# One decoder layer on one core: convolution, SiLU and latent norms placed beside the in-projection, late loads behind the first barrier, and the inverse's second half made by a transpose

**Profile.** How to read it: one execution, slowest core, us unless ns; L and a number is a source line. 1 busy time by engine, 2 the same in 40 slices (tenths; PEclk the granted TensorE clock), 3 DMA queues, 4 the chain that set the end, 5 groups by cost and what they waited for, 6 DMA issues and landing times. The chain is left out here.

```text
span 1743.0 us, 31107 instructions
## 1 busy us (share of the span) xinstructions
PE 1561.1 (90%) x10945; PEld 1295.2 (74%) x10945; DVE 809.7 (46%) x1552; ACT 625.9 (36%) x1634; POOL 64.9 (4%) x77
## 2 busy tenths in 40 slices
PE   2999677629999999999999988999788999998999
PEld 1599434408989898989989875434434999998998
DVE  2311577775555564655555551333566222224221
ACT  3022233444555555545554540000214233334121
POOL 0000000031000000000000000000000000000000
PEclk8999886869999999999999998999889999998999
DMA  7022000022213131313222208044103323331331
GB/s 238 0 73 72 16 0 1 11 68 62 80 44 94 43 92 47 94 43 85 58 67 69 55 1 312 8 139 177 46 1 99 92 78 96 96 96 41 90 108 51
DMA packets 190622, 128.29 MB, mean 74 GB/s; under 512 B 49240, under 2 KB 175953, under 8 KB 190468
## 3 DMA queue, kind: packets, MB, share of 16 engines
q1 hardware_dynamic: 190476, 126.52, 25.3%
HBM read 120.20 MB, written 6.37 MB: 73 GB/s over the span
## 5 line engine op out<-in xcount | busy, mean ns | idle before, releaser
L1683 DVE TENSOR_REDUCE arena<-arena 128x4 f32<-128x512 f32 x256 | 175.5, 686 | 193.3 <-ACT arena L1526 192.8
L1343 PE MATMUL bank<-wka,turned 128*128 128x260 f32 x1536 | 251.3, 300 | 4.1 <-DVE turned L1673 1.1
L1343 PE MATMUL bank<-wkb,turned 128*128 128x256 f32 x1536 | 237.3, 291 | 0.0
L1343 PEld LDWEIGHTS bank<-wka,turned 128*128 128x128 f32 x1536 | 202.9, 192 | 10.9 <-DVE turned L1673 8.7
L1343 PEld LDWEIGHTS bank<-wkb,turned 128*128 128x128 f32 x1536 | 202.3, 191 | 0.0
L2276 PE MATMUL bank<-h_high,ffn_high 128*128 128x260 f32 x704 | 142.5, 284 | 3.0 <-DVE h_low L2334 3.0
L2276 PE MATMUL bank<-h_low,ffn_high 128*128 128x260 f32 x704 | 142.7, 284 | 0.0
L2276 PE MATMUL bank<-h_high,ffn_low 128*128 128x260 f32 x704 | 142.1, 284 | 0.0
L1511 ACT ACTIVATE turned<-bank 128x256 fp32r<-128x256 f32 x257 | 98.1, 382 | 109.8 <-PE bank L1326 109.7
L1526 ACT ACTIVATE arena<-bank 128x256 f32<-128x256 f32 x256 | 98.2, 383 | 97.5 <-PE bank L1343 97.5
L1523 ACT ACTIVATE arena<-bank 128x256 f32<-128x256 f32 x256 | 98.3, 384 | 84.1 <-PE bank L1343 81.3
(11 more groups left out here) (409 smaller groups left out, 2542.9 us busy)
## 6 DMA issues: line engine op xcount, KB each, us to landing
arena<-in_cache_mla_ckv SPq DMA_DIRECT2D x256, 128.0 KB, 2.1
arena<-in_ffn_w_gate SPq DMA_DIRECT2D x22, 512.0 KB, 4.0
arena<-in_ffn_w_up SPq DMA_DIRECT2D x22, 512.0 KB, 5.2
arena<-in_ffn_w_down SPq DMA_DIRECT2D x16, 704.0 KB, 4.9
arena<-in_w_in SPq DMA_DIRECT2D x16, 512.0 KB, 3.9
arena<-in_cache_mla_kpe SPq DMA_DIRECT2D x256, 32.0 KB, 1.8
arena<-in_x_prompt SPq DMA_DIRECT2D x8, 512.0 KB, 6.3
arena<-in_w_mix_out SPq DMA_DIRECT2D x2, 2048.0 KB, 11.2
```

Source lines behind the costliest of these rows:

```text
L1343: last = nc.tensor.matmul(dst, t[:, (2 * part + k) * P:(2 * part + k + 1) * P], w4[:, wpart, k, cl], start=(m == 0), stop=(m == len(SPLIT) ...
L1683: nc.vector.tensor_reduce(ssq[r][:, n, :], square[n % 2].rearrange("p (h w) -> p h w", h=H), AX, ALU.add).then_inc(p_r, 1)
```

**Old kernel.**

| What | Value |
|---|---|
| Median of 3 runs | 1748.48 us |
| Profiled execution, its own time | 1744.74 us |
| Its span in the trace | 1743.0 us |
| Mean granted clock of TensorE, share of 2.4 GHz | 0.942 |
| Busy share: TensorE, DVE, ACT, POOL | 90%, 46%, 36%, 4% |

**Computes.**

```python
h = rms_norm(x, norm_mix_g)
qkv, gz, b, a, q_a, kv_a = jnp.split(h @ w_in, IN_SPLITS, axis=-1)   # 1536, 512, 4, 4, 384, 320 columns
conv = sum(qkv_ext[:, i:i + t] * w[i] for i in range(4)); conv = silu(conv)   # per channel, 4 taps
q, k = l2_norm(q), l2_norm(k); gates g, beta from a, b
# gated DeltaNet, chunk by chunk (here 4 chunks of 128 tokens, 4 heads):
t_mat = inverse(I + a_mat)        # 128x128 lower triangular, per chunk and head
# latent attention: c = rms_norm(kv_a[:256]) * gain, k_pe = rope(rms_norm(kv_a[256:]) * gain)
# queries from rms_norm(q_a) @ w_q_b; causal attention over 512 tokens; 8 sample rows over 32 cached pages each
x = x + concat(y_gdn, y_mla) @ w_mix_out; x = x + memory attention; x = x + swiglu(x)
```

**Modification.**

- The nineteen late loads move out of stage 1 into the block of stage 2 (`late_loads`), behind a new first load, that of the convolution's weights.
- Offsets in the arena are laid out anew, so that the convolution's output and the scratch of the first norms fit into stage 2. `hT`'s low part is written in three pieces (3, 1 and 4 of 8 blocks, behind the tails of tiles 1, 2 and 3) where it was two (5 and 3, tiles 1 and 2). The q/k/v rows at the end of the sequence are kept apart (`last3`), since stage 3's `A_Q` now lies over `qkv`.
- Squares, inverse norms, scaling and rope of q_a and kv_a move from stage 3 to stage 2, between the tails and the evacuations. The convolution's taps and its SiLU move there too, the taps on DVE two blocks at a time behind every second low part, first tap and SiLU on ACT between evacuations. ACT's and DVE's loops there are written out.
- `beside=Convolution` leaves the attention; the SiLU of the convolved blocks leaves the features.
- In the page loop the transpose of X is no longer updated by its own product: TensorE transposes the updated X in slot `sd + 2` and DVE copies it. `g_x[n + 1]` is raised behind the first subtraction; TensorE waits for the copy (`g_xte`) in the next level's slot `sm`.

```diff
-    A_HT = 0
-    A_X = 4160
-    A_XN = 9280
-    A_RING = 11328
-    A_TAILW = 15424
+    A_TAILW = 0
+    A_X = 6144
+    A_RING = 11864
+    A_HT = 15960
+    A_SQ1 = A_HT
+    A_ROT1 = A_SQ1 + 3520
...
+    A_Q = A_QKV
+    A_QAT = A_QKV + 3840
+    A_CT = 6144
...
+    def late_loads(sp):
...
+    LOW_AT = (0, 3, 4, KD)
+    h_low = [rounded(f"h_low{n}", at_, (LOW_AT[n + 1] - LOW_AT[n]) * TA)
+             for n, at_ in enumerate((A_X + KD * TA, A_HT + KD * TA, A_RH + 4096))]
     ring_low = [rounded(f"ring_low{s}", A_RING + 1024 * s, KD * P) for s in range(4)]
...
+
+            sp.dma_start(cw48, io["gdn_conv_w"].rearrange("o w (c p) -> (o w c) p", p=P)).then_inc(conv_in, 16)
+            late_loads(sp)
+            with sp.Fori(1, 4) as i:
...
+                if n == len(TAILS) - 3:
+                    pe.wait_ge(conv_in, 16)
+                    nc.tensor.transpose(bank[7][:, 0:TAPS * NCC], cw48, ident[0:TAPS * NCC, 0:TAPS * NCC]).then_inc(conv_turned, 1)
+            pe.wait_ge(tp_free, len(TAILS))
+            pe.wait_ge(h_split, 3)
+            pe.wait_ge(conv_chain, 1)
+
...
+            act.wait_ge(tp_free, len(TAILS))
+            for v, (src, w) in zip(sq_first, ((qa, QL), (kv[:, :, 0:KL], KL), (kv[:, :, KL:KL + RO], RO))):
+                nc.scalar.activation(v, src, ACT.Square).then_inc(s3_sq, 1)
+            inverse_norms(act, Steps(act, sem("s2_act")), (0, 1, 2))
+
+            def silu(pair):
+                act.wait_ge(conv_chain, 6 * pair + 7)
+                for c in (2 * pair, 2 * pair + 1):
+                    nc.scalar.activation(cv(c), cv(c), ACT.Silu)
+
+            for i in range(3):
+                for s in range(4):
+                    c = i * 4 + s
+                    evacuate(i, s, qkv[:, c, 3:3 + T], qkvs[:, c, :])
+                    if s:
+                        split_high(i + 1, s - 1)
+                    act.wait_ge(pj_free, 4 + c + 1)
+                    nc.scalar.activation(cv(c), chunks(qkv[:, c, 0:T]), ACT.Copy, scale=cw[:, 0, c:c + 1]).then_inc(conv_first, 1)
...
+                    if s % 2 and c > 2:
+                        silu(c // 2 - 1)
+                split_high(i + 1, 3)
+            silu(NCC // 2 - 1)
+            for s in range(4):
+                evacuate(3, s, zraw[:, s, 0:T], zraw[:, s, T:TA])
...
+                    k0, k1 = LOW_AT[t - 1], LOW_AT[t]
+                    nc.vector.tensor_tensor(h_low[t - 1][:], hT.rearrange("p k n -> p (k n)")[:, k0 * TA:k1 * TA],
+                                            h_high[:, k0 * TA:k1 * TA].bitcast(F32), ALU.subtract).then_inc(h_split, 1)
+                if n == len(TAILS) - 2:
+                    dve.wait_ge(conv_turned, 1)
+                    nc.vector.tensor_copy(cw, b3(7, TAPS, NCC)).then_inc(conv_chain, 1)
...
+            def convolve(pair):
+                for m in range(6 * pair, 6 * pair + 6):
+                    c, t = CONV_STEPS[m]
+                    dve.wait_ge(conv_chain, max(m, 1))
+                    if t == 1:
+                        dve.wait_ge(conv_first, c + 1)
+                    nc.vector.scalar_tensor_tensor(cv(c), chunks(qkv[:, c, t:t + T]), cw[:, t, c:c + 1], cv(c),
+                                                   ALU.mult, ALU.add).then_inc(conv_chain, 1)
+
...
+            dve.wait_ge(small_in, SMALL_IN)
+            for n in range(3):
+                dve.wait_ge(s3_sq, n + 1)
+                nc.vector.tensor_reduce(sums3[n], sq_first[n], AX, ALU.add).then_inc(s3_ss, 1)
+            divide(dve, 0, qa).then_inc(s3_qa, 1)
+            st(divide(dve, 1, kv[:, :, 0:KL]))
+            st(nc.vector.tensor_tensor(kv[:, :, 0:KL], kv[:, :, 0:KL], row(r_kv, P, NTA, KL), ALU.mult))
+            st(divide(dve, 2, kv[:, :, KL:KL + RO]))
+            st(nc.vector.tensor_tensor(kv[:, :, KL:KL + RO], kv[:, :, KL:KL + RO], row(r_kr, P, NTA, RO), ALU.mult))
+            rope(st, rot1, kv[:, :, KL:KL + RO].unsqueeze(2), 1, angles(C_COS, 1), angles(C_SIN, 1)).then_inc(s3_c, 1)
+            for i in range(1, 4):
+                for s in range(4):
+                    split_low(i, s)
+                    if s % 2:
+                        convolve(2 * (i - 1) + s // 2)
+            dve.wait_ge(conv_chain, len(CONV_STEPS) + 1)
+            nc.vector.tensor_copy(last3, qkv[:, :, T:T + TAPS - 1])
...
-                    if beside:
-                        beside.step(dve, n, n_items + 2)
...
             nc.scalar.activation(zS[:], zraw, ACT.Silu).then_inc(f_sil, 1)
-            act.wait_ge(conv_done, 1)
-            for c in range(NCC):
-                nc.scalar.activation(cv(c), cv(c), ACT.Silu).then_inc(f_sil, 1)
...
-                dve.wait_ge(f_sil, c + 2)
                 nc.vector.tensor_tensor(chunks(sqr[c]), cv(c), cv(c), ALU.mult).then_inc(f_ss, 1)
...
+                        if n:
+                            pe.wait_ge(g_xte, c * (LEVELS - 2) + n)
                         for h in range(H):
...
                         pe.wait_ge(g_me[n], c + 1)
                         for h in range(H):
                             last = nc.tensor.matmul(G0[:, h * CH:(h + 1) * CH], xx[:, H + h, :], mlev[:, h, :], start=True, stop=True)
-                        if n < LEVELS - 2:
-                            for h in range(H):
-                                last = nc.tensor.matmul(G1[:, h * CH:(h + 1) * CH], mlev[:, h, :], xx[:, H + h, :], start=True, stop=True)
                         last.then_inc(g_d, 1)
+                    if slot == sd + 2 and n < LEVELS - 2:
+                        constant_wait(pe)
+                        pe.wait_ge(g_x[n + 1], c + 1)
+                        for h in range(H):
+                            last = nc.tensor.transpose(G1[:, h * CH:(h + 1) * CH], xx[:, h, :], ident)
+                        last.then_inc(g_xt, 1)
                 if slot == S_W:
...
                         dve.wait_ge(g_x[n], c + 1)
-                        last = nc.vector.tensor_tensor(xx[:, 0:H, :], xx[:, 0:H, :], heads(G0[:]), ALU.subtract)
-                        if not whole:
-                            last.then_inc(g_x[n + 1], 1)
-                    if slot == sd + 1 and whole:
-                        nc.vector.tensor_tensor(xx[:, H:2 * H, :], xx[:, H:2 * H, :], heads(G1[:]), ALU.subtract).then_inc(g_x[n + 1], 1)
+                        nc.vector.tensor_tensor(xx[:, 0:H, :], xx[:, 0:H, :], heads(G0[:]), ALU.subtract).then_inc(g_x[n + 1], 1)
+                    if slot == sd + 2 and whole:
+                        dve.wait_ge(g_xt, c * (LEVELS - 2) + (n + 1))
+                        nc.vector.tensor_copy(xx[:, H:2 * H, :], heads(G1[:])).then_inc(g_xte, 1)
```

More of the change, by code:

```diff
@@ L414, in row_part, with chunks, cv @@
             return part3(h_high)[:, k, cols]
-        lo = k * TA if k < K_CUT else (k - K_CUT) * TA
-        return h_low[int(k >= K_CUT)][:, lo + cols.start:lo + cols.stop]
+        n = sum(k >= a for a in LOW_AT[1:-1])
+        lo = (k - LOW_AT[n]) * TA
+        return h_low[n][:, lo + cols.start:lo + cols.stop]
+    A_CV, A_S4 = 0, 10500
+    cvn = at(A_CV, NCH, NCC, CH)
+    cb = cvn[:, 0, :, :]
+    def chunks(v):
+        return v.rearrange("p (n w) -> p n w", n=NCH)
+    def cv(c):
+        return cvn[:, :, c, :]
@@ new lines, in build_in @@
+    qnT = at(A_QNT, H, TA)
+    qpT = at(A_QPT, H, TA, p=RO)
+    knT = at(A_KNT, H, T)
+    vP = at(A_V, NT, H * HD)
+    kpT = at(A_QA, T, p=RO)
+    wkT = at(A_WKT, H * 2, P)
+    scr = at(A_SQ, 3840)
+    rot = at(A_ROT, 2560)
+    scr1, rot1 = at(A_SQ1, 3520), at(A_ROT1, 640)
+    stats = sb("stats", [P, 128])
+    wqb = at(A_WQB, 3, 768)
+    s3_ss, s3_rs = sem("s3_summed"), sem("s3_rstd")
+    s3_qa, s3_c, s3_t, s3_e = sem("s3_qa_ready"), sem("s3_c_ready"), sem("s3_turned"), sem("s3_evacuated")
@@ new lines, in build_in, with inverse_norms, divide @@
+    NORMS = [NTA, NTA, NTA, NTA * H, NTA * H, NTA * H]
+    WIDTH = [QL, KL, RO, HD, RO, HD]
+    def inverse_norms(act, st, norms):
+        for n in norms:
+            m, w = NORMS[n], WIDTH[n]
+            act.wait_ge(s3_ss, n + 1)
+            st(nc.scalar.activation(sums3[n], sums3[n], ACT.Ln, scale=1.0 / w, bias=eps[:]))
+        for n in norms:
+            nc.scalar.activation(sums3[n], sums3[n], ACT.Exp, scale=-0.5).then_inc(s3_rs, 1)
+    def divide(dve, n, v):
+        m, w = NORMS[n], WIDTH[n]
+        dve.wait_ge(s3_rs, n + 1)
+        return nc.vector.tensor_tensor(v, v, col(sums3[n], P, m, w), ALU.mult)
@@ new lines, in rope @@
+    def rope(st, scratch, v, m, cos, sin):
+        x1, x2 = v[:, :, :, 0:HALF], v[:, :, :, HALF:RO]
+        a, b, c, d = (scratch[:, n * NTA * m * HALF:(n + 1) * NTA * m * HALF].rearrange("p (t m w) -> p t m w", t=NTA, m=m) for n in range(4))
+        st(nc.vector.tensor_tensor(a, x1, cos, ALU.mult))
+        st(nc.vector.tensor_tensor(b, x2, sin, ALU.mult))
+        st(nc.vector.tensor_tensor(c, x2, cos, ALU.mult))
+        st(nc.vector.tensor_tensor(d, x1, sin, ALU.mult))
```

(44 more changed lines are left out.)

135 lines of the change are left out of this document (37 added, 98 removed).

**Predicted.** The prediction took TensorE, busy for 90% of the span, to bound the kernel, so only removing its work or waits pays. Its terms summed to -56.1 us, from 1744.74 to 1688.6, median 1692, range 1680 to 1706.

**Outcome.** The edit saved 3.4% of the run time.

The changed kernel takes 1687.52 us (median of 4 runs, 1684.68 to 1689.45) beside 1748.34 for the kernel before (4 runs, 1747.36 to 1750.80): ratio 0.9656, 95% interval 0.9630 to 0.9682, 60.8 us less. I had forecast 56.3 less by the same medians. The profiled execution took 1684.68 us, its span is 1682.8 and its mean granted clock 0.953.

What follows compares the result with a forecast made beforehand.

Steps and rivals of the forecast that it cites:

- Late loads, -11.3: First barrier: DVE instead of SP's load issues ends the block, tails start at 28.1 instead of 39.41, 11.3 us less.
- clock's -0.7: Tails: a shorter wait before them means less time at the lower clock level, 0.7 us less, between 0 and 1.45.
- Latent norms, -15.7: Stage 3: with norms done in stage 2, products start 4.3 us after the block's start, not 20.0; 15.7 us less.
- Convolution and SiLU in stage 2: 0: Stage 2: DVE and ACT take on taps and SiLU while TensorE stays the bound; no cost.
- Attention, load -3.6: Attention's start: the wait for one small load goes, first score at about 266.45, 3.6 us less.
- Attention, taps -11.6: Attention: without DVE's taps TensorE's 12.4 us of waits shrink to 2 and the drain loses 1.2; 11.6 us less.
- Page loop, -9.2 and -4: Page loop: four transposes replace eight passes in 20 slots, 9.2 us less; stalls behind the subtraction shrink, 4 us less.
- Rival 1: Attention: the clock stays up into it, small items become bound by DVE, some 9 us less, 1683; chance 0.12.
- Rival 2: Page loop: levels wait for the copy 0.5 us in 16 slots and old waits stay, 1704; chance 0.11.
- rival 3: Stage 2 becomes DVE's or ACT's as cover runs out, at most 25.3 us more, 1717; chance 0.07.
- rival 4: First barrier: it doesn't move the tails because weights still land, 1704 at worst; chance 0.03.
- Rival 5: Page loop: the clock drops behind the transposes in slots `sd + 2`, eating the gain or reaching 1748; chance 0.02.

Runs made afterwards that it cites:

- stage2_twice: Changed kernel with six more scratch tap steps on DVE behind each pair's six in stage 2: 1689.0 us, ratio 0.9645.
- loads_back: Changed kernel with the nineteen late loads issued in stage 1 again, ahead of the barrier: 1701.42 us, ratio 0.9721.
- after_again: The changed kernel once more, unaltered, to see which parts of its profile repeat: 1685.97 us, ratio 0.9645.
- norms_back: Changed kernel with squares, inverse norms, scaling and rope of q_a and kv_a at the head of stage 3 again: 1706.03 us, ratio 0.9747.
- stage2_thrice: Changed kernel with 12 more scratch tap steps on DVE behind each pair's six in stage 2: 1699.49 us, ratio 0.9709.
- taps_beside: Changed kernel with 36 unused tap steps of the old size added on DVE beside the MLA attention: 1700.17 us, ratio 0.9705.
- sub_later: Kernel before with the page loop's second subtraction moved from slot sd + 1 to sd + 2, products kept: 1746.78 us, ratio 0.9988.
- big_first: Changed kernel with the MLA attention's large items (last query tile) first: 1686.6 us, ratio 0.9638.
- warm_big: Changed kernel with transposes of constants in the two gaps ahead of the attention and its large items first: 1687.57 us, ratio 0.9651.
- warm_items: Changed kernel with transposes of constants in the two gaps ahead of the attention and in its first eight items: 1686.09 us, ratio 0.9633.

**Why the prediction was right, step by step.**

- **What bounds the kernel.** Right: the edits that took waits and passes from TensorE paid, and work put on DVE and ACT in stage 2 cost nothing, up to twice the tap steps (stage2_twice).
- **Late loads, -11.3.** Measured 11.8 (39.4 to 27.6; loads_back gives the same from the other side). The tail weights were no limit: they landed 14.0 us behind their issue at 5.80, well before the tails. The *clock's -0.7* was too sure: the tails took 49.2 to 52.3 us over ten kernels with the early start, 50.8 in the mean, against 50.5 to 52.0 and 51.0 in four with the late one, so the term is nearer 0. In seven of the ten a low stretch of 3.4 to 6.8 us begins at their start all the same, as here in after_again's, where the tails start at 27.82:

```profile
27.20:30.60 3.40, 2.78 (x5) 1.54 (x6) 1.07 (x6) 2.73 (x1) 0.00 (x0) 0.51 0.41 71
```

- **h's low part in pieces, features: 0.** Groups start 0.86 us behind the last tail copy as before (0.87), and the stretch from features to loop is 60.7 to 63.1 us, 61.8 to 62.3 before.
- **Latent norms, -15.7.** 15.8 by norms_back. A wait of 11 us there can also leave the clock down for the products behind it, which I had not counted: up to 1.8 in norms_back, nothing in the kernel before.
- **Convolution and SiLU in stage 2: 0.** Groups 92.3 us in every kernel but stage2_thrice.
- **Attention, load -3.6.** From the first product of stage 3 to the first score it was 66.7 us (203.38 to 270.06) and is 63.4 (174.44 to 237.81): 3.3.
- **Attention, taps -11.6** (bounds -8 and -13.7). 12.6 in the first pair, of which the taps on DVE are 10.9 by taps_beside. The 2 us of waits that I left in the drain were exact (0.98 and 0.98).
- **Page loop, -9.2 and -4.** 13.9 at equal clock. Of the stalls 3.8 us went, close to the forecast 4, but mostly not for my reason, the transposes as a cover: the slot alone gave 2.7 of them (sub_later). That the term came out is in good part luck. The fewer passes have the rest, some 10, which no run has by themselves.
- **Rival 1** didn't come in the change: 0.50 in 234.7 to 258.6. **Rival 2** (levels wait for the copy), **rival 3** (DVE bounds stage 2) and **rival 4** left no row. **Rival 5**, the loop's clock: 20 slots have four transposes where four products were, and it fell no more often (1 to 3 times, 2 or 3 without the edit), so the edit didn't cost the clock. The Trainium skill, TensorE: Matmul & The Clock Gate, Part 4, says that the full clock doesn't engage for transpose mode. The loop alone is a weak test of that, since its transposes stand among many products; the 44 transposes of stage 3, alone on TensorE, disagree with it in the change too (rows in the last section).
- **The bounds.** Those that I gave for the single terms add up to 1685 and 1713 around 1692, not to 1678 and 1710; 1687.5 lies near the lower one. The range that I forecast holds it either way.

Against the profiled pair (60.1 us) the sum of 56.1 was 4 short: 0.5 at the barrier, 0.6 in the tails, 1.0 in the attention, 0.7 and 2.5 in the loop, less 0.2 in stage 3 and 1.2 that the features took longer. The largest, 2.5, is low stretches of the clock at the chunks' ends, of which no step of mine spoke.

**What to carry to other kernels.**

A barrier waits for a queue's issues too: loads that nobody needs before it belong behind it, and here they cost what the issues took, not what the data took. When work is moved beside a bounding engine, add up the other engine's time over the pair or round in which the buffers turn over, not over the stage; here twice the steps were free and three times were not. And compare one stretch over many kernels' profiles before a gain of 1 to 3 us in it is put down to an edit.

**What was not expected of the hardware.**

- The clock's low stretch was worth 6.6 us of this kernel's time at one place, the attention (big_first beside warm_big). And executions of one program differ: warm_items took 1677.6 in one run, at a mean granted clock of 0.958, and 1690.2 in another, at 0.949.
- TensorE was busy for 23.3 of the 23.9 us between 234.7 and 258.6 in the change, and the granted clock stayed at 0.50 throughout; 44 transposes behind a wait of 4.4 us, starting at 225.18, had raised it within 2.7 us. The rows of these transposes, and then the row of that low stretch:

```profile
225.20:227.80 2.60, 2.60 (x13) 2.46 (x14) 2.50 (x4) 0.00 (x0) 0.00 (x0) 0.50 0.00 0
227.90:232.30 4.40, 4.24 (x33) 3.22 (x31) 4.26 (x7) 0.00 (x0) 0.00 (x0) 1.00 0.00 0
...
234.70:258.60 23.90, 23.29 (x68) 15.02 (x68) 10.73 (x44) 6.59 (x23) 0.00 (x0) 0.50 0.00 1
```

- A stop of 2 us at the end of a chunk, with a low stretch of 3.4 us behind it, costs 1.3 us on top of itself, and a stop of 1.5 us at the next end cost nothing more.
